# Attention probabilities turned by a product with a diagonal of reciprocals

### Which function is being tuned?

```python
# neighbourhood (two layers, 6 heads, 512 queries, 256 local + 256 context keys)
p = jax.nn.softmax(s, axis=-1).astype(v.dtype)
o = jnp.einsum('bhnqis,binshd->bnqhd', p_loc, vb) + jnp.einsum('bhnqk,bkhd->bnqhd', p_ctx, vc)
# context (6 heads, 256 queries, 256 keys)
s = jnp.einsum('bqhd,bkhd->bhqk', q * HEAD_DIM ** -0.5, k).astype(jnp.float32)
p = jax.nn.softmax(s, axis=-1).astype(v.dtype)
return jnp.einsum('bhqk,bkhd->bqhd', p, v)
# low rank (8 heads, 512 queries, 512 keys)
p = jax.nn.softmax(s, axis=-1).astype(v.dtype)
return jnp.einsum('bhqk,bkhd->bqhd', p, v)
# memory (4 heads of 256, 512 queries, 256 keys)
s = jnp.einsum('bshd,bmhd->bhsm', q, k).astype(jnp.float32) * MEM_HEAD_DIM ** -0.5
p = jax.nn.softmax(s, axis=-1).astype(v.dtype)
o = jnp.einsum('bhsm,bmhd->bshd', p, v).reshape(B, S, MEM_HEADS * MEM_HEAD_DIM)
```

### What does the change do?

The exponentials stay unscaled. The reciprocal of each query's sum scales a 128x128 unit matrix, and the block of exponentials is multiplied as weights with that diagonal, where before it was transposed. GpSimd in the neighbourhood waits, before it writes a diagonal again, for the turning two units before. VectorE's order in the neighbourhood changes too: a unit's sums are inverted one step sooner.

```diff
--- before.py
+++ after.py
@@ -1096,6 +1096,7 @@
         group = 2 if paired else 1
         pbuf = [tmp[:, i * width:(i + 1) * width] for i in range(4)]
         pt = [tmp[:, (4 + i) * width:(5 + i) * width].rearrange("p (k q) -> p k q", k=nk) for i in range(4)]
+        shares = tiles_in(P, tmp[:, 8 * width:8 * width + 4 * P])
         stat = self.small[:, 0:16].rearrange("p (a b) -> p a b", a=4)
         score_banks, turn_banks, out_banks = banks or ((0, 1, 2, 3), (4, 7) if paired else (4,), (6,) if paired else (5, 6, 7))
         spsum = [self.bank(b, width) for b in score_banks]
@@ -1147,7 +1148,7 @@
                     else:
                         arrive(pe, "turned", u)
                     for j in range(nk):
-                        mm = pe.transpose(tpsum[u % len(tpsum)][:, j * P:(j + 1) * P], pbuf[u % 4][:, j * P:(j + 1) * P], self.ident)
+                        mm = pe.matmul(tpsum[u % len(tpsum)][:, j * P:(j + 1) * P], pbuf[u % 4][:, j * P:(j + 1) * P], shares[u % 4], start=True, stop=True)
                     mm.then_inc(turned.up(), 1)
 
                 def values(g):
@@ -1208,7 +1209,7 @@
                     b = u % 4
                     dve.wait_ge(exped.sem, exped.at(u + 1))
                     settle(dve, dve.reciprocal(stat[:, 3, b:b + 1], stat[:, 2, b:b + 1]), vstep)
-                    dve.tensor_scalar(pbuf[b], pbuf[b], stat[:, 3, b:b + 1], None, ALU.mult).then_inc(normed.up(), 1)
+                    dve.tensor_scalar(shares[b], self.ident, stat[:, 3, b:b + 1], None, ALU.mult).then_inc(normed.up(), 1)
 
                 def store(s):
 
@@ -1454,6 +1455,7 @@
         cos, sin = self.rope_table[:, 0:S], self.rope_table[:, S:2 * S]
         rotated = self.sig("rotated")
         pt = w[:, 3072:5120].rearrange("p (u e t q) -> p u e t q", u=2, e=2, t=4)
+        shares = self.high[1][:, 1024:1536].rearrange("p (u e q) -> p u e q", u=2, e=2)
         gt = self.bias_rooms
         stat = self.small[:, 0:24].rearrange("p (u a e) -> p u a e", u=4, a=3)
         half = [slice(0, 64), slice(64, 128)]
@@ -1484,7 +1486,7 @@
                         if u >= 1:
                             pe.wait_ge(copied.sem, copied.at(2 * u + e - 1))
                         for t in range(4):
-                            mm = pe.transpose(tps[e][:, t * P:(t + 1) * P], pbuf[u % 4][:, e, t * P:(t + 1) * P], self.ident)
+                            mm = pe.matmul(tps[e][:, t * P:(t + 1) * P], pbuf[u % 4][:, e, t * P:(t + 1) * P], shares[:, u % 2, e, :], start=True, stop=True)
                         mm.then_inc(turned.up(), 1)
 
                 def values(u):
@@ -1580,8 +1582,10 @@
                 pool.memset(gt[:, 0:2, :, 256:512], 0.0).then_inc(zeroed.up(), 1)
                 for u in range(units):
                     pool.wait_ge(inverted.sem, inverted.at(u + 1))
+                    if u >= 2:
+                        pool.wait_ge(turned.sem, turned.at(2 * (u - 1)))
                     for e in range(2):
-                        pool.tensor_scalar(pbuf[u % 4][:, e, :], pbuf[u % 4][:, e, :], stat[:, u % 4, 2, e:e + 1], None, ALU.mult).then_inc(normed.up(), 1)
+                        pool.tensor_scalar(shares[:, u % 2, e, :], self.ident, stat[:, u % 4, 2, e:e + 1], None, ALU.mult).then_inc(normed.up(), 1)
 
             @block.vector
             def _(dve):
@@ -1630,10 +1634,13 @@
                     settle(dve, dve.memset(self.cond, 0.0), vstep)
                     dve.tensor_copy(self.cond[:, :, 30:32], self.cond_kept).then_inc(conditioned.up(), 1)
                 dve.wait_ge(zeroed.sem, zeroed.at(1))
+                invert(0)
+                top(2)
                 for u in range(units):
-                    invert(u)
-                    for ready in range(2 if u == 0 else u + 3, min(u + 4, units)):
-                        top(ready)
+                    if u + 1 < units:
+                        invert(u + 1)
+                    if u + 3 < units:
+                        top(u + 3)
                     if u == 2:
                         dve.wait_ge(table_landed.sem, table_landed.at(16))
                         dve.wait_ge(values_copied.sem, values_copied.at(21))
```

### What does the profiler show before the change?

The page is one execution under the profiler, slowest core; times in us unless marked ns, Lnnn a source line. Parts: engine busy times, 40 slices in busy tenths (PEclk is TensorE's granted clock), DMA queues, the critical chain, the costliest instruction groups (busy, mean ns, idle before and its releaser), DMA issues. The chain is left out here.

```text
span 2631.0 us, 35181 instructions
## 1 busy us (share of the span) xinstructions
PE 2457.0 (93%) x14842; PEld 1907.8 (73%) x14842; DVE 1344.2 (51%) x2152; ACT 860.4 (33%) x1370; POOL 308.7 (12%) x249
## 2 busy tenths in 40 slices
PE   6999889999999999999799999998988999998977
PEld 4887558888887887997579999774843578873333
DVE  4323654666667323324647777337656766432213
ACT  3324442433325113224344434224331653330001
POOL 0501420000001000302400001000032110012112
PEclk8999989999999999999999999999998999999999
DMA  6113721111111222125412222430200114359997
GB/s 254 65 52 122 272 106 49 65 65 64 65 58 40 67 66 75 66 67 193 163 64 81 97 97 66 156 105 16 76 32 10 49 49 145 144 202 371 421 421 327
DMA packets 56669, 322.32 MB, mean 123 GB/s; under 512 B 8061, under 2 KB 14205, under 8 KB 24573
## 3 DMA queue, kind: packets, MB, share of 16 engines
q1 hardware_dynamic: 44798, 300.27, 30.8%
q0 software_dynamic: 5696, 12.59, 1.3%
q10 hardware_dynamic: 6016, 7.18, 0.8%
HBM read 315.82 MB, written 12.58 MB: 125 GB/s over the span
## 5 line engine op out<-in xcount | busy, mean ns | idle before, releaser
L1000 PE MATMUL ps<-work_rounded,ring_rounded 128*128 128x512 f32 (+1 forms) x2016 | 533.4, 352 | 11.2 <-DVE work_rounded L398 5.8
L1000 PE MATMUL ps<-xn_rounded,ring_rounded 128*128 128x512 f32 (+2 forms) x2304 | 541.2, 347 | 0.0
L2144 PE MATMUL ps<-xn_rounded,ring_rounded 128*128 128x258 f32 (+2 forms) x2816 | 531.6, 311 | 0.0
L2144 PEld LDWEIGHTS ps<-xn_rounded,ring_rounded 128*128 128x128 f32 x2816 | 411.7, 189 | 30.9
L1000 PEld LDWEIGHTS ps<-xn_rounded,ring_rounded 128*128 128x128 f32 x2304 | 372.1, 190 | 57.4 <-issue 0.2
L1000 PEld LDWEIGHTS ps<-work_rounded,ring_rounded 128*128 128x128 f32 x2016 | 333.5, 190 | 69.9 <-DVE work_rounded L398 9.8
L1000 PE MATMUL ps<-big_rounded,ring_rounded 128*128 128x512 f32 (+1 forms) x1200 | 320.9, 358 | 17.4 <-DVE big_rounded L900 9.2
L900 DVE TENSOR_TENSOR ring_rounded<-ring,ring_rounded 128x2048 fp32r<-128x2048 f32 (+4 forms) x107 | 192.1, 1796 | 260.4 <-ACT ring_rounded L864 260.2
L2144 PE MATMUL ps<-work_rounded,ring_rounded 128*128 128x256 f32 (+1 forms) x1232 | 278.4, 307 | 1.5 <-PEq L807 1.5
L864 ACT ACTIVATE ring_rounded<-ring 128x2048 fp32r<-128x2048 f32 (+4 forms) x107 | 160.9, 1505 | 293.7 <-PE ps L1000 275.8
L1000 PEld LDWEIGHTS ps<-big_rounded,ring_rounded 128*128 128x128 f32 x1200 | 197.8, 190 | 58.7 <-DVE big_rounded L900 10.4
(11 more groups left out here) (438 smaller groups left out, 3116.8 us busy)
## 6 DMA issues: line engine op xcount, KB each, us to landing
ring<-in_stream SPq DMA_DIRECT2D x141, 1024.0 KB, 4.9
big<-in_experts SPq DMA_DIRECT2D x44, 1024.0 KB, 27.0
ring<-in_stream SPq DMA_DIRECT2D x32, 704.0 KB, 4.0
ring<-in_experts SPq DMA_DIRECT2D x22, 1024.0 KB, 27.4
xn<-in_experts SPq DMA_DIRECT2D x15, 1024.0 KB, 28.3
work<-in_experts SPq DMA_DIRECT2D x15, 1024.0 KB, 28.0
big<-in_first_modulation SPq DMA_DIRECT2D x8, 1024.0 KB, 14.2
work<-in_bias ACTq DMA_DIRECT2D x20, 256.0 KB, 4.2
```

Source lines behind the costliest of these rows:

```text
L1000: mm = pe.matmul(out[:, a - u.first:b - u.first], lhs, rhs, start=j == 0 and n == 0 and not u.onto, stop=j == terms - 1 and n == len(passe ...
L2144: mm = pe.matmul(out[:, a:b], ws[:, k, :], x[k][:, a - base:b - base], start=k == 0 and n == 0, stop=k == KT - 1 and n == 2)
```

### What were the times without the change?

| | |
|---|---|
| median of three runs | 2644.78 us |
| the profiled execution's own time | 2632.76 us |
| its span | 2631.0 us |
| TensorE busy in the span | 2457.0 us (93%) |
| VectorE, ScalarE, GpSimd busy | 1344.2, 860.4, 308.7 us |
| first neighbourhood stage and what precedes it, 236 to 305 us: TensorE, VectorE, ScalarE, GpSimd busy | 59.09, 44.49, 38.13, 34.53 of 69.00 us |
| second one, 1216 to 1294 us | 65.82, 41.97, 37.99, 37.85 of 78.00 us |
| within the context attention, 314 to 335 us | 18.60, 11.62, 8.96, 0.00 of 21.00 us |
| within the low-rank attention, 2050 to 2135 us | 80.39, 66.14, 58.54, 4.26 of 85.00 us |
| within the memory attention, 2274 to 2312 us | 32.99, 29.36, 22.99, 0.00 of 38.00 us |

### What happened to the run time?

Change in run time: +0.57%.

The changed kernel takes 2661.06 us (median of five runs, 2658.55 to 2661.8); the kernel before, run beside it, 2644.78 us (2635.7 to 2647.76). The ratio is 1.0057, with a 95% interval of 1.003 to 1.0084: the change costs between 8 and 22 us, 16 us by the medians. The profiled execution of after took 2661.8 us, its span is 2660.0 us. TensorE is busy for 2501.8 us (before 2457.0), VectorE for 1336.4 (1344.2), GpSimd for 261.6 (308.7).

What follows compares the result with a forecast made beforehand. TensorE was taken to set the pace: 14.8 + 3.7 + 2.8 + 22.3 us of extra records, less 19 us of GpSimd waits, gives 24.6, cut to about 23 (2667 us); forecast set at 2665 us, range 2651 to 2678 us.

Steps and rivals of the forecast that it cites:

- 376 more records at 0.116 us: TensorE in the three shared-routine attentions (184) and two neighbourhood stages (192): each transpose becomes two records, about 43 us more.
- The low-rank attention: Attention over low-rank queries and keys: 128 more TensorE records add 14.8 us; VectorE's shorter scaling gives nothing back.
- The neighbourhood: Two neighbourhood stages: 192 more records cost 22.3 us; GpSimd waits come back, at most 20.2 us, counted as 19.
- The memory attention: Attention over the memory, in the shared routine: additional TensorE records cost 3.7 us, nothing given back.
- The context attention: Context's attention, in the shared routine: additional TensorE records cost 2.8 us, some of which may hide behind its strips.
- The sum: Whole kernel: 14.8 + 3.7 + 2.8 + 22.3 - 19 = 24.6 us slower.
- The median: Whole kernel's time: from 2644.78 to 2665 us, range 2651 to 2678 us; slower by over 0.5% had chance 0.75.
- the cut of some 4 us: Whole kernel: 24.6 lowered to about 23 us for context hiding, then 2667 to 2665 us for the lower profiled execution.
- The way to the other side: Product with the diagonal goes in one record, 0.117 us; only the neighbourhood's 19 us count, about 2625 us; over 0.5% faster: 0.05.

### Why was the prediction right, and which of its terms were not?

- **The main cause.** The kernel is slower, 2661.06 us for 2644.78, because its turnings take TensorE twice the time. A transpose of 128x128 f32 is one record on TensorE, a product with a diagonal two. The forecast counted 376 more records at 0.116 us, about 43 us. With nothing but the product turned back into a transpose, which leaves the division by the sums out, the changed kernel fell from 2661.06 to 2617.42 us, by 43.6 us. TensorE sets the pace in most of these stages, so nearly the whole length of the records shows in the time. The records themselves show what one costs: in the low-rank attention two records of 512 columns take 0.86 us from the start of the scores to the start of the turning, 0.43 us each, and one of 128 columns takes 0.116 us, so (430 - 116) / 384 = 0.82 ns a column, about two cycles of 2.4 GHz. By this estimate a transpose, one record, takes two cycles a column and a product, two records, four. The Trainium skill, "FP8 and Floating Point Precision", "TensorE Precision Notes", gives true f32 four passes; the four cycles a column agree with it, if a pass takes one column in a cycle. The Trainium skill, "TensorE: Matmul & The Clock Gate", "Terms", calls the transpose mode four times faster for f32; here it is twice as fast as the product (one record for two, 0.117 us each), and the measurement decides.

- **The low-rank attention.** Forecast 14.8 us, since TensorE hardly waits for anything there; the stage grew by 14.01 us, from 64.66 to 78.67 us. VectorE's shorter scaling (286 for 486 ns) brought no more than the 0.5 us by which the stage with plain transposes is under that of before (64.12 us). Right.

- **The neighbourhood.** Forecast 22.3 us of records against 19 us of waits that come back, 3.3 us net; the two stages grew by 1.89 + 0.30 = 2.2 us, and with this part of the change alone the kernel took 2639.3 us, ratio 0.9992 (0.9969 to 1.0014). Right in size: the second records cost 10.43 us in each stage, and the waits gave back 8.54 + 9.62 = 18.2 us where they were removed without any new record. The reason was only half right: the forecast let the smaller scaling and the sooner inversion work together. The sooner inversion does it alone: with VectorE's new order alone, GpSimd still scaling 2 x 128x512, the stages were 8.54 and 9.62 us shorter than before and the kernel took 2616.18 us. And the changed kernel does without it: with VectorE's old order put back it stayed at 2657.52 us. (There the smaller scaling and TensorE's longer turning work together; no run has the smaller scaling alone.) What TensorE had waited for was a chain: scores of the unit two ahead, their maxima and some other work on VectorE, only then the inversion of sums that had been ready for almost 9 us, then 3.1 us of GpSimd. In the changed kernel that gain pays for most of TensorE's extra records in these two stages.

- **The memory attention.** Forecast 3.7 us, measured 1.88 us. Mis-sized: TensorE's weight loads also waited there for VectorE's copies of the output, 3.6 us before and 2.0 us after, so the longer turning ran in part within a wait.

- **The context attention.** Forecast 2.8 us, less what hides behind its strips; measured 6.85 us. Mis-sized, and mostly not by records: the granted clock in this stage was 1.00 in the profile of before and 0.84 in that of after, which is about 5 us (an estimate, 0.16 x 33.01 us). With plain transposes in the changed kernel the stage took 28.42 us at 0.88, and with the old order 30.02 us at 0.94.

- **The sum.** Forecast 24.6 us. At an equal granted clock the estimate was a good one: a line through 39 runs of before, time against clock, falls by 2.1 us for each 0.001, and the changed kernel's five runs lie 24 us above it; the five runs of before at 0.981 have a median of 2634.7 us, 26 us under the changed kernel, whose runs have 0.980 to 0.982. The two parts agree with that: 43.6 us for the second records, less the 17 to 18.5 us by which the kernels without the waits and without second records (plain transposes, new order alone) are quicker than before at 0.981. That the five stages of the two profiles add up to 24.93 us is in part luck: it holds the 5 us of clock, and another 4.1 us of the spans' 29.0 lie outside these stages.

- **The median.** The forecast cut its sum to 23 us and then set 2665 us, a rise of 20; measured are 16.3 us by the medians, 2661.06 us, inside the range. The forecast of over 0.5% slower came true by 0.57%, with an interval of 0.3 to 0.84%. The forecast had no term for the main part of what lies between 26 and 16 us: the kernel before loses time at a lower clock in most of its runs: in 39 of them the mean granted clock lies between 0.973 and 0.984, and in 24 of these below 0.978. The changed kernel's five runs had 0.980 to 0.982. That the cut of some 4 us, made for other reasons, went the same way is luck. One execution of before at 0.975 took 2651.63 us, and its context attention 38.94 us instead of 26.16, at a granted clock of 0.61 instead of 1.00 over that stage.

- **What brings the lower level on stays open.** It is not the waits for GpSimd alone. In that slower execution the level fell twice: behind two waits for GpSimd, 1.60 and 1.87 us long, which cost 2.67 us, and again in the context attention behind a wait of 2.35 us for VectorE, which cost 12.8 us. The first fall came in two of the three profiles that have these waits for GpSimd and in none of the five without. The second came in seven of the eight profiles, the changed kernel's too, and only its length differs. The quick execution of before has all these waits and stays at 1.00. The runs fit as badly: without the waits for GpSimd the changed kernel, with either order, and the kernel with only the new order had 0.980 to 0.984, but those with plain transposes and with only the neighbourhood changed reached down to 0.977 and 0.978. The Trainium skill, "TensorE: Matmul & The Clock Gate", "What's actually happening", says that the number of matmuls at the lower level at a kernel's start differs from run to run. What these profiles show is a fall in the middle of a kernel, whose coming and length differ from run to run.

- **The way to the other side** (the product going in one record, 2625 us) did not come: the 192 blocks of the neighbourhood left 384 records, the 184 of the other attentions 368.

### What carries over to other kernels?

Folding a scale into a TensorE transpose is not free in f32: here it doubled the transpose's records, and where TensorE sets the pace each cost nearly its whole 0.116 us, whichever slower engine was relieved. Before moving work off an engine that is waited for, look at when its input was ready: here the sums lay for almost 9 us behind work of later units, and the order of two calls on VectorE alone took the kernel from 2646.27 to 2616.18 us. Compare times at the same granted clock: here the medians are 16 us apart, but the runs of both kernels at 0.980 to 0.982 some 24 to 26 us. A stage of one profile wants the same look: the mean clocks of the two profiles were alike, 0.981 and 0.982, and still the context attention had 1.00 in one and 0.84 in the other.

### What did the runs show of the hardware?

The same program had mean granted clocks of 0.973 to 0.984 from run to run, and one stage of it took 26.16 us in one profile and 38.94 us in another, at 1.00 and 0.61. A product of 128x128 by 128x128 in f32 left two records and a transpose one, each 0.116 to 0.118 us behind the one before. GpSimd's scaling falls less than its columns: 1562 ns for 512, 602 ns for 128, so some 0.28 us of each are fixed if the rest is proportional ((1562 - 602) / 384 = 2.5 ns a column). VectorE's has 486 and 286 ns.
